# Routing counts in 16 bits, the shared down matrix scaled on POOL, and VectorE's work regrouped ahead of the experts

### Which function is being tuned?

```python
def moe_ffn(h, w_router, router_bias, w_eg, w_eu, w_ed, w_sg, w_su, w_sd):
    ...
    scores = jax.nn.sigmoid((t @ w_router).astype(jnp.float32))
    choice = scores + router_bias.astype(jnp.float32)
    ...
    _, idx = lax.top_k(jnp.where(expert_mask, choice, -jnp.inf), TOP_K)
    w = jnp.take_along_axis(scores, idx, axis=-1)
    w = w / jnp.sum(w, axis=-1, keepdims=True) * ROUTED_SCALE
    gates = jnp.einsum('tk,tke->te', w, jax.nn.one_hot(idx, N_EXPERTS, dtype=jnp.float32))
    ...
    shared = (jax.nn.silu(t @ w_sg) * (t @ w_su)) @ w_sd
    return (routed + shared).reshape(b, s, d)

    # the caller
    x = x + g1 * (merged @ w_out[layer])
    h2 = rmsnorm(x, norm2_g[layer]) * (1.0 + sc2) + sh2
    x = x + g2 * moe_ffn(h2, w_router[layer], ...)
```

### What was edited?

Four things are changed together.

1. The mask is also written as a 16-bit tensor `sel16`, and the counting products read it with 16-bit triangular and all-one matrices; several token blocks share one product, and the second half takes five products in place of eleven. VectorE writes the 16-bit mask first.
2. POOL multiplies the shared expert's down matrix by the gate row `g2b`, once it is loaded and after POOL's first 16 table writes. ScalarE's high part of this matrix waits for it. Each `sdn` bank is then added to `x2` by VectorE straight from PSUM, with no copy by ScalarE and no scaling.
3. VectorE's three low parts of the first expert's weights (`xlo`) and the second half's gates move from behind the last `sdn` bank to places among the shared expert's steps. The four multiplications of the shared expert's activations (`sactm`) come before its four transposes, the low part of the down matrix comes after `counts`, and an `sdn` product waits for its own token block alone.
4. The first expert's transposes go to two other PSUM banks and wait for its gathered rows and the counts; the wait for the `sdn` banks comes behind them.

```diff
@@ plan_steps @@
     item("slots", 0)
+    item("wsd", 0)
...
     item("counts", 0)
+    counts0 = steps[-1]
     out(x, 2, ui=1)
+    item("gates", 1, part=0)
     out(x, 3)
-    item("xhi", 2)
-    item("sact", 0)
-    out(y, 0, 1)
-    item("xhi", 0)
-    out(y, 2, 3, 4)
+    item("sactm", 0)
+    for t in range(NT):
+        item("sact", t)
+    item("gates", 1, part=1)
+    for u in FIRST:
+        item("xhi", u)
+    item("xlo", 2)
+    out(y, 0, 1, 2)
+    item("xlo", 0)
+    out(y, 3, 4)
     item("tok", 0)
-    item("xhi", 1)
-    out(y, 5, 6, 7)
+    out(y, 5)
+    item("xlo", 1)
+    out(y, 6, 7)
...
-    y["u"][0].update(at=sgu1, lo_at=pos1)
+    y["u"][0].update(at=pos1, lo_at=counts0)
@@ route (VectorE) @@
-            TS(rt[:, 3, ts, :], rt[:, 2, ts, :], -2.0e30, None, ALU.is_lt).then_inc(S["sel_ready"], 1)
-            v.wait_ge(S["sel_ready"], c + 1)
+            TS(sel16[:, ts, :], rt[:, 2, ts, :], -2.0e30, None, ALU.is_lt).then_inc(S["sel_ready"], 1)
+            L(TS(rt[:, 3, ts, :], rt[:, 2, ts, :], -2.0e30, None, ALU.is_lt))
@@ sp_moe @@
             for t in range(NT):
-                sp.wait_ge(S["stage_used"], USED - 8 + 2 * (t + 1))
+                sp.wait_ge(S["proj_free"], out_index["sdn", 0] + 2 * (t + 1))
                 sp.dma_start(x2_dram[:, t * D:(t + 1) * D], x2[:, t, :]).then_inc(S["x2_out"], 16)
@@ pe_moe @@
             pe.wait_ge(S["cnt_ready"], 1)
-            pe.wait_ge(S["stage_used"], USED)
             pe.wait_ge(S["m_x0"], 16)
-            to_T(xg[:, 0, :]).then_inc(S["xt_ps"], 1)
+            to_T(xg[:, 0, :], 5).then_inc(S["xt_ps"], 1)
+            pe.wait_ge(S["proj_free"], OUTS)
@@ vec_moe @@
-            for n in range(3):
-                first_lo(n)
-            gates(v, L, 1)
@@ POOL @@
+                if kind_ == "wsd":
+                    u = next(q["base"]["u"][0] for q in steps if q["tag"] == ("sdn", 0))
+                    raw_wait(pool, u)
+                    rows = raw[u["n"] % RING].rearrange("p (k n) -> p k n", n=D)
+                    nc.gpsimd.tensor_tensor(rows, rows, g2b[:].unsqueeze(1).to_broadcast([P, 2, D]),
+                                            ALU.mult).then_inc(S["wsd_ready"], 1)
@@ ScalarE @@
             def split_hi(u):
+                if u is scaled:
+                    a.wait_ge(S["wsd_ready"], 1)
                 raw_wait(a, u)
...
-                    if s["ui"] == 0:
+                    if s["ui"] == 0 or tag[0] == "sdn":
                         continue
@@ TensorE @@
-                    elif name == "sdn" and o == 0:
-                        pe.wait_ge(S["sT_lo"], NT)
+                    elif name == "sdn":
+                        pe.wait_ge(S["sT_lo"], o // 2 + 1)
...
                     pe.wait_ge(S["sel_ready"], tag + 1)
-                    for t in range(2 * tag, 2 * tag + 2):
-                        for j in range(t):
-                            M(psum[:, 7, t * NE:(t + 1) * NE], ones[:], rt[:, 3, j, :], start=(j == 0), stop=False)
-                        ins = M(psum[:, 7, t * NE:(t + 1) * NE], before[:], rt[:, 3, t, :], start=(t == 0), stop=True)
+                    cols = lambda a, b: psum[:, 7, a * NE:b * NE].rearrange("p (n e) -> p n e", e=NE)
+                    count = lambda dst, w_, rhs, **se: M(dst, w_[:], rhs, skip_group_check=True, **se)
+                    t = 2 * tag
                     if tag:
-                        for j in range(NT):
-                            ins = M(psum[:, 7, NT * NE:(NT + 1) * NE], ones[:], rt[:, 3, j, :], start=(j == 0),
-                                    stop=(j == NT - 1))
+                        for j in range(2):
+                            count(cols(2, 5), ones16, sel16[:, j, :].unsqueeze(1).to_broadcast([P, 3, NE]),
+                                  start=(j == 0), stop=False)
+                        count(cols(3, 5), ones16, sel16[:, 2, :].unsqueeze(1).to_broadcast([P, 2, NE]), start=False,
+                              stop=False)
+                        count(cols(4, 5), ones16, sel16[:, 3:4, :], start=False, stop=False)
+                        ins = count(cols(2, 4), before16, sel16[:, 2:4, :], start=False, stop=True)
+                    else:
+                        count(cols(0, 2), before16, sel16[:, 0:2, :], start=True, stop=False)
+                        ins = count(cols(1, 2), ones16, sel16[:, 0:1, :], start=False, stop=True)
@@ VectorE @@
+                elif name == "sdn":
+                    o = s["o"]
+                    cols = slice(o % 2 * 512, (o % 2 + 1) * 512)
+                    v.wait_ge(S["proj_done"], done)
+                    TT(x2[:, o // 2, cols], x2[:, o // 2, cols], dense_bank(done - 1), ALU.add).then_inc(
+                        S["proj_free"], 1)
...
-                    L(TT(buf, buf, (g1b if name == "out" else g2b)[:, cols], ALU.mult))
+                    L(TT(buf, buf, g1b[:, cols], ALU.mult))
...
-                elif kind == "sact":
+                elif kind == "sactm":
                     for t in range(NT):
                         v.wait_ge(S["proj_free"], out_index[("sgu", 0)] + t + 1)
                         TT(sgu[:, t, 0:FE], sgu[:, t, 0:FE], sgu[:, t, FE:], ALU.mult).then_inc(S["sa_ready"], 1)
```

More of the change, by code:

```diff
@@ L82, in __call__ @@
     def __call__(self, name, shape, dt=F32):
-        size = int(np.prod(shape[1:])) * 4
+        size = int(np.prod(shape[1:])) * (2 if dt == BF16 else 4)
         t = self.nc.alloc_sbuf_tensor_at(name, shape, dt, offset=self.at)
@@ L402, in build @@
     causal16 = sb("causal16", [P, P], BF16)
+    ones16 = sb("ones16", [P, P], BF16)
+    before16 = sb("before16", [P, P], BF16)
     colp = sb("colp", [P, 113])
@@ L527, in build @@
     lgs = sb("lgs", [P, T])
+    sel16 = sb("sel16", [P, NT, NE], BF16)
     sh2p = sb("sh2p", [P, D])
@@ L573, in build @@
             "sel_ready", "pos_ps", "addr_ready", "table_far", "table_set", "table_in", "tok_ready",
-            "sa_ready", "sT_ps", "sT_hi", "sT_lo", "x2_out", "cnt_ready", "rp_in", "jlt_ready")
+            "sa_ready", "sT_ps", "sT_hi", "sT_lo", "x2_out", "cnt_ready", "jlt_ready", "wsd_ready")
         sem(*[f"m_raw{i}" for i in range(9)])
@@ L590, in stages_out @@
             name = s["tag"][0] if isinstance(s["tag"], tuple) else None
-            return name in ("out", "sdn", "ga", "modp") or (
+            return name in ("out", "ga", "modp") or (
                 s["kind"] == "branch" and s["tag"][1] > 0)
@@ L596, in build @@
         USED = sum(1 for s in steps if stages_out(s))
-        x2_at = USED - 2 * NT - NT
         spill_at = sum(1 for s in itertools.takewhile(lambda s: s["kind"] != "spill", steps) if stages_out(s))
@@ L605, in route @@
             v.wait_ge(S["lg_ev"], c + 1)
-            v.wait_ge(S["rp_in"], 16)
+            v.wait_ge(S["ga_in"], 64)
             L(TT(rt[:, 1, ts], rt[:, 0, ts], rbias[:].unsqueeze(1).to_broadcast([P, 2, NE]), ALU.add))
@@ L660, in slots, with gates @@
             V.tensor_copy(addr8i[:, ts], addr8[:, ts]).then_inc(S["addr_ready"], 1)
-        def gates(v, L, c):
+        def gates(v, L, c, part=None):
             V = nc.vector
@@ L666, in gates @@
             ts = slice(2 * c, 2 * c + 2)
[L667 to L673, removed]
+            if part != 1:
+                L(TT(rt[:, 5, ts], rt[:, 0, ts], rt[:, 3, ts], ALU.mult))
+                sums = rk[:, 0, 0:2]
+                L(V.tensor_reduce(sums, rt[:, 5, ts], AX, ALU.add))
+                L(V.reciprocal(sums, sums))
+                L(TS(sums, sums, ROUTED_SCALE, None, ALU.mult))
+                L(TT(rt[:, 5, ts], rt[:, 5, ts], sums.unsqueeze(2).to_broadcast([P, 2, NE]), ALU.mult))
+            for t in range(2 * c, 2 * c + 2) if part is None else (2 * c + part,):
                 over_k = lambda ap: ap.unsqueeze(1).to_broadcast([P, TOPK, NE])
@@ L764, in sp_moe @@
             load(0, 0, (2,), True)
-            sp.wait_ge(S["stage_used"], USED - 8)
+            sp.wait_ge(S["stage_used"], USED)
             sp.dma_start(g2_dram, g2b[:]).then_inc(S["x2_out"], 16)
@@ L856, in pe_moe, with to_T @@
         def pe_moe(pe, M, tr, three):
-            xt_dst = lambda k: psum[:, k // 4, (k % 4) * P:(k % 4 + 1) * P]
-            def to_T(src):
+            def to_T(src, b0=0):
                 for k in range(KD):
-                    ins = tr(xt_dst(k), src[:, k * P:(k + 1) * P], ident[:])
+                    ins = tr(psum[:, b0 + k // 4, (k % 4) * P:(k % 4 + 1) * P], src[:, k * P:(k + 1) * P], ident[:])
                 return ins
@@ L953, in split, with x_hi @@
                     A(ring[:, slot, 1, :], rawm[slot][:], ACT.Copy).then_inc(S["m_hi2"], 1)
-            def x_hi(par):
-                return A(xT[par][:, :, 0, :], psum[:, 0:2].rearrange("p b (k t) -> p (b k) t", t=P), ACT.Copy)
+            def x_hi(par, b0=0):
+                return A(xT[par][:, :, 0, :], psum[:, b0:b0 + 2].rearrange("p b (k t) -> p (b k) t", t=P), ACT.Copy)
             def silu_to(dst, par):
@@ L966, in act_moe @@
```

(51 more changed lines are left out.)

### What does the profiler show before the change?

One profiled execution on the slowest core, in us unless ns is written; L12 is line 12 of the kernel. 1 busy time (PEld: TensorE's weight loads), 2 busy tenths in 40 slices (PEclk: granted clock), 3 DMA queues, 4 the chain that ended last, 5 costly groups with the idle time before them and its releaser, 6 DMA issues.

```text
span 1821.1 us, 22799 instructions
## 1 busy us (share of the span) xinstructions
PE 1577.7 (87%) x7266; PEld 1229.0 (67%) x7267; DVE 1298.8 (71%) x1648; ACT 953.3 (52%) x1176; POOL 292.0 (16%) x280
## 2 busy tenths in 40 slices
PE   6899889899999999999896679999998799999950
PEld 1676667687667776677675557877776678777740
DVE  2785856466765867757757588888886658888858
ACT  2335536434344344352522258878785658888730
POOL 2000000000201201001103412322223222222210
PEclk9999999999999999999997789999998989999985
DMA  8122121264333233221532189999997759999948
GB/s 287 64 76 70 47 70 47 72 216 140 110 99 116 75 101 114 92 69 47 197 132 74 56 298 351 376 372 355 357 370 285 271 204 378 359 358 354 349 172 357
DMA packets 108834, 361.43 MB, mean 198 GB/s; under 512 B 19932, under 2 KB 30368, under 8 KB 81856
## 3 DMA queue, kind: packets, MB, share of 16 engines
q1 hardware_dynamic: 81120, 295.20, 44.4%
q0 software_dynamic: 22688, 45.29, 6.7%
q10 hardware_dynamic: 4928, 19.78, 2.7%
HBM read 352.18 MB, written 43.66 MB: 217 GB/s over the span
## 4 chain that ended last, share of the span: by engine, by line
PE 54%; DVE 19%; DMA 14%; ACT 6%; issue 6%; ACTq 1%; SPq 0%; DVEq 0%; another core or an unknown queue 0%; POOL 0%; POOLq 0%
PE psum L1502 15%; PE psum L1504 14%; PE psum L1503 14%; DMA rawm<-in_w_exp_down 5%; DMA rawm<-in_w_exp_up 4%; DVE ring L1029 2%; PE psum L861 2%; DVE cv L2060 2%; DMA ysum<-y_rows 1%; ACT ring L953 1%; ACT hl L1275 1%; DVE ofin L1111 1%; PE psum L1696 1%; PE psum L1749 1%; DVE hl L1835 1%
## 5 line engine op out<-in xcount | busy, mean ns | idle before, releaser
L1029 DVE TENSOR_TENSOR ring<-rawm,ring 128x2048 fp32r<-128x2048 f32 x189 | 429.4, 2287 | 49.3 <-ACT ring L953 48.9
L953 ACT ACTIVATE ring<-rawm 128x2048 fp32r<-128x2048 f32 x189 | 362.5, 1919 | 84.3 <-DMA rawm<-in_w_exp_down 43.7
L1502 PE MATMUL psum<-ring,xT 128*128 128x512 f32 x528 | 223.8, 424 | 28.2 <-DVE ring L1029 23.1
L1835 DVE TENSOR_TENSOR hl<-raw,hl 128x2048 fp32r<-128x2048 f32 x59 | 135.0, 2292 | 117.7 <-ACT hl L1275 117.1
L1504 PE MATMUL psum<-ring,xT 128*128 128x512 f32 x528 | 210.7, 399 | 0.0
L1503 PE MATMUL psum<-ring,xT 128*128 128x512 f32 x528 | 210.1, 398 | 0.0
L1502 PE MATMUL psum<-hl,hT 128*128 128x512 f32 x416 | 171.2, 412 | 6.4 <-DVE hT L2140 3.6
L806 POOL DMA_INDIRECT y_rows<-yb,row_of x64 | 98.8, 1544 | 447.4 <-ACT yb L995 420.9
L1504 PE MATMUL psum<-hl,hT 128*128 128x512 f32 x416 | 165.5, 398 | 0.0
L1503 PE MATMUL psum<-hl,hT 128*128 128x512 f32 x416 | 165.4, 398 | 0.0
L1502 PEld LDWEIGHTS psum<-ring,xT 128*128 128x128 f32 x528 | 101.7, 193 | 56.2 <-DVE ring L1029 23.4
(11 more groups left out here) (374 smaller groups left out, 2962.0 us busy)
## 6 DMA issues: line engine op xcount, KB each, us to landing
rawm<-in_w_exp_down SPq DMA_DIRECT2D x64, 1024.0 KB
rawm<-in_w_exp_gate SPq DMA_DIRECT2D x64, 1024.0 KB
rawm<-in_w_exp_up SPq DMA_DIRECT2D x64, 1024.0 KB
raw<-in_w_in SPq DMA_DIRECT2D x36, 1024.0 KB, 5.1
modraw<-in_w_ada SPq DMA_DIRECT2D x64, 256.0 KB, 2.9
ysum<-y_rows ACTq DMA_DIRECT2D x16, 1024.0 KB, 9.0
raw<-in_w_ada SPq DMA_DIRECT2D x8, 1024.0 KB, 9.9
raw<-in_w_branch_b SPq DMA_DIRECT2D x8, 1024.0 KB, 5.1
```

What stands on the lines that cost most here:

```text
L953: A(ring[:, slot, 1, :], rawm[slot][:], ACT.Copy).then_inc(S["m_hi2"], 1)
L1029: TT(ring[:, slot, 0, :], rawm[slot][:], ring[:, slot, 1, :].bitcast(F32), ALU.subtract).then_inc(S["m_lo2"], 1)
L1502: M(dst, lhs(0), rhs(0), start=first, stop=False)
L1835: TT(hl[:, slot, 0, :], raw[slot][:], hl[:, slot, 1, :].bitcast(F32), ALU.subtract).then_inc(S["lo_done"], 1)
```

### How fast was the old version?

| | |
|---|---|
| median of 3 executions | 1806.47 us (1806.16 to 1807.84) |
| span of the profiled execution | 1821.1 us |
| PE (matmul) busy | 1577.7 us, 87% |
| DVE (VectorE) busy | 1298.8 us, 71% |
| ACT (ScalarE) busy | 953.3 us, 52% |
| POOL busy | 292.0 us, 16% |
| moved by DMA | 361.43 MB, mean 198 GB/s |
| chain that ended last | PE 54%, DVE 19%, DMA 14%, ACT 6%, issue 6% |

### Did it help?

New time over old: 1.0051, so slower.

The changed kernel took 1817.72 us (median of 6 executions, 1814.72 to 1819.88) against 1807.32 us (6 executions, 1806.16 to 1813.36) before: a ratio of 1.0051, with a 95% interval of 1.0037 to 1.0065. It is slower by half a per cent, some 9 us, where 9 us less was forecast. The recorded execution took 1818.59 us; its span is 1816.8 us.

What follows compares the result with a forecast made beforehand. It took the nearly gapless expert weight stream as the bound: release 6.5 us earlier with the first gather, plus 2 to 3 us of closed idle shares, counted as 9 us: 1806.5 - 9 = 1797.5 us, 1790 to 1803.5 in 8 of 10 cases.

Steps and rivals of the forecast that it cites:

- POOL's scaling fits between its table writes: POOL's multiplication of the shared down matrix, 4 to 8 us, fits between table writes; overrunning to 1011 us would cost 1 us.
- The addresses come 3.5 us earlier: Second half's counting products after the mask shrink from 5 us to about 1.5 us, so slot addresses come 3.5 us earlier.
- The sixteen table writes stay 20 us: POOL's sixteen table writes, 20 us from 1014.50 to 1034.93 us, were claimed to stay as they are.
- the gather moves 6.5 us earlier: Earlier addresses and earlier table reading together move the first gather from 1042.86 to about 1036.4 us, 6.5 us.
- The earlier reading of the table: With only the addition left of the shared down product's work, VectorE reads the slot table as it lands; 3 us.
- TensorE's first expert starts earlier by VectorE's chain: VectorE's three splits and gates, moved into the shared expert's waits, let the second transposes start nearly 8 us earlier.
- the 14 us forecast: TensorE's first expert was to start about 14 us earlier in all, not all of it reaching the end.
- the release of the weights: Expert weights stream almost without gaps; their release moves only with the first gather, 6.5 us, plus 2 to 3 us behind.
- The way to slower that was named: Denser start makes weights, stores of x and scatters collide; the 730 us stream loses 1.5%, 11 us: 1808.5 or more; slower 0.05.

### Why was the prediction wrong?

The main cause is two costs outside the forecast's sum, 3 to 4 us and about 5 us, which together make up the loss of 8 to 9 us: POOL's multiplication stops VectorE in the chain that makes the slot addresses, and the shorter TensorE code moves the experts' loop to a place where its first jump back waits for code. With the multiplication left out, and with it the factor that it applies, the changed kernel went from a ratio of 1.0042 to 1.0021, with TensorE's code filled up to its old length to 1.0011, and with both to 0.9995 (0.9978 to 1.0012). Each ratio is uncertain by 0.0013 to 0.0017, some 3 us, so the split between the two is rough. The gain of 9 us that was forecast did not come either: without both costs the kernel was as fast as before, for the reasons further down.

Times below are counted from the start of the VectorE operation that writes the second half's mask. The kernel before was recorded twice; its first record, from which the forecast was made, spans 1821.1 us, its second 1803.9 us.

**"POOL's scaling fits between its table writes" failed.** The size was right (4 to 8 us forecast, 4.61 measured) and the place too; but it was priced as POOL's time alone. While POOL multiplied, the VectorE operation then under way took 5.06 to 5.30 us in place of 0.2 to 0.3, in four records with four different operations, and it ended 0.1 to 0.2 us after POOL's. Addresses were ready 9.3 us after the mask with the multiplication and 4.3 us without. The Trainium skill, "SBUF — State Buffer", section "Who interferes with whom", says that VectorE (in some modes, or with two inputs in SBUF) and GpSimd, POOL here, contend for one pair of ports, which the first to issue keeps for its whole instruction while the other stands still. The trace agrees on the standing still: 5.06 to 5.30 us beside a multiplication of 4.59 to 4.61. It does not show which issued first; VectorE's records begin 0.4 to 0.6 us ahead of POOL's. The second part of the change alone (the multiplication, and the addition straight from PSUM) put into the kernel before cost 3 us (ratio 1.0016).

**Not in the forecast at all: the place of the loop.** The new counting makes TensorE's code 2,240 bytes shorter (35 instructions by the traces). After its first pass through the experts' loop TensorE then stood still for 3.3 to 4.3 us, in five records of kernels with that code, and from one expert's output copy to the next it took 14.5 to 15.5 us there against 9.8. The stall costs more than its length: in the 4 us behind it the granted clock was 0.57 and 0.65 in the changed kernel's two records against 1.00 in the second record of before, a mean of its two levels, 0.50 (1.2 GHz) and 1.00 (2.4 GHz), and that expert took 1.6 us longer. Waits on a past event that restored the old length took the stall away (0.53 us left, 6 us faster), and filling up the kernel before until its loop lay at the changed kernel's place, one block of 16,384 bytes on, brought the stall into it (2.94 us, ratio 1.0019). That the place in the code decides is shown. That the wait is for a block of code is read from a packet of 16,384 bytes on an instruction queue: in all eleven records the loop's first transposes begin 3.0 to 3.1 us after this packet starts, and where TensorE stalls the packet starts only about when its last product ends. The Trainium skill, "Runtime: NRT & Kernel Launch", section "Instruction fetch mechanics", has code come in blocks of 16 KiB and a taken branch out of the loaded window wait for its target's block. The runs agree with the size and the branch.

**"The addresses come 3.5 us earlier" was mis-sized.** The forecast took 5 us of counting from a record in which TensorE ran at a clock of 0.50 after idling 6.5 us. In the second record of the kernel before it ran at 1.00 and counted in 2.7 us, 2.3 of which VectorE filled with other work. Without the multiplication the gain was 2.1 us (6.4 to 4.3 us after the mask); with it the addresses came 2.9 us later than in that record.

**"The sixteen table writes stay 20 us" and "the gather moves 6.5 us earlier" failed.** From the first write to the end of the last they took 20.4 and 20.7 us before and 24.5 us after. Three writes took 2.1 to 2.4 us and the first gather 2.83 us: each met one of the 2.29 us subtractions that had been moved there, and ended 0.8 to 0.9 us behind it. VectorE's line for the write that began at 1025.29 us:

```profile
1024.37 2.29 DVE L1026 TENSOR_TENSOR ring<-rawm,ring 128x2048 fp32r<-128x2048 f32 x1
```

It ends at 1026.66 us and the write at 1027.49. The earlier reading of the table, 3 us of the forecast's 6.5, was worth 0.6 us: from the end of the last write to the first gather it took 7.9 us in the first record of before, but 5.6 in the second, and 5.0 in the changed kernel. Without the multiplication the longer writes ate the faster counting: the first gather came 34.7 us after the mask, 33.6 us in the second record of before. With it, 39.6.

**"TensorE's first expert starts earlier by VectorE's chain" was right, and worth almost nothing at the end.** The second token rows' transposes began 10.7 us after the first gather in place of 17.1, 6.4 us of the nearly 8 forecast:

```profile
1049.68 1.94 PE L872 MATMUL psum<-ident,xg 128*128 128x128 f32 x8 [2.54 <-DVE xT L1045]
```

As the gather came later, they began only 0.3 us earlier after the mask than in the second record of before, in place of the 14 us forecast. And the third expert's up weights wait until the stores of x2 have landed, which are issued right behind 3 MB of weights; ScalarE stood 5.9 us for them (4.9 to 6.4 in the runs with the earlier chain):

```profile
1069.45 1.91 ACT L964 ACTIVATE ring<-rawm 128x2048 fp32r<-128x2048 f32 x1 [5.92 <-DMA rawm<-in_w_exp_up]
```

From first gather to first output copy it took 34.5 us against 35.2. Issuing the stores first took this wait away and made a kernel with the scaling back on VectorE faster, by 8 us by the ratios (1.0017 to 0.9974) and by 4.4 us up to the sixth output copy in the records. The forecast had named the release of the weights as the limit, but counted 2 to 3 us of gain behind it.

**The range and the rival missed.** The way to slower that was named, a weight stream that loses 1.5% over 730 us, did not happen: from ScalarE's sixth copy of an expert's output to the last one it took 620.4 and 622.0 us in the changed kernel, and 626.2 and 620.9 us in the two records of before. The loss was made ahead of the sixth copy, in the 130 us behind the mask. So the time came out slower, but not by the mechanism that the forecast had named for it.

### What carries over to other kernels?

In this kernel, work put into a hole of POOL's timeline was not free, because VectorE had no hole there, and long VectorE operations moved beside POOL's indirect transfers lengthened those: look at both engines' timelines before moving work. An earlier start is worth what the next transfer in line gives back: follow the order in which loads and stores were queued to the first wait that does not move. Where a loop with a large body follows, look at its first turns for stalls without a releaser before blaming an edit for a few us, and record the kernel before twice when its record is far above its timed median.

### What did the runs show of the hardware?

- A VectorE operation that meets a POOL multiplication (128x2048, 4.61 us) takes until POOL's end, 5.06 to 5.30 us in place of 0.2 to 0.3; a POOL indirect transfer that meets a VectorE subtraction of 2.29 us ends 0.8 to 0.9 us behind it.
- 2,240 bytes less of TensorE code cost a stall of 3.3 to 4.3 us at one jump back, and some 5 us of the kernel's time; the same length of code, made of waits, gave them back.
- After that stall the granted clock was 0.57 and 0.65 for 4 us, against 1.00 without it, and the expert took 1.6 us longer.
- The same counting products took 5.0 us at a granted clock of 0.50 and 2.7 us at 1.00 in two executions of one kernel.
